# Hybrid decoder layer on eight cores: down projection's second pass reversed with four weight chunks kept, embedding products two steps behind their gate

## What was changed

The embedding product of a tile runs two steps after its gate product for every tile. In the down phase the second pass begins with the last four chunks of the first, still in the ring, and goes through the others from the 18th back to the first; a window takes 84 loads where it took 88. The matmuls are the same in number and shape.

```diff
-    GATE = (2, 4, 7, 10)
-    PLE = (3, 5, 8, 11)
+    GATE = (1, 4, 7, 10)
+    PLE = (3, 6, 9, 12)
...
-    NCU = 88
+    KEPT = NR // 2
+    NCU = 44 + NF + NF - KEPT
+
+    def down_chunk(pair, j):
+
+        if pair == 0:
+            return 44 + j
+        return 44 + NF - 1 - j if j < KEPT else 44 + NF + j - KEPT
+
+    def down_f(c):
+
+        return c - 44 if c < 44 + NF else NF - 1 - KEPT - (c - 44 - NF)
...
-        def down(w, f, pair):
-            ring_wait(pe, NCU * w + 44 + NF * pair + f)
+        def down(w, j, pair):
+            m = NCU * w + down_chunk(pair, j)
+            f = down_f(down_chunk(pair, j))
+            ring_wait(pe, m)
             pe.wait_ge(s_gt, NF * w + f + 1)
-            m = NCU * w + 44 + NF * pair + f
...
-                                    rhs=ring[m % NR][:, 512 * hf:512 * (hf + 1)], start=(f == 0), stop=(f == NF - 1))
-                    if f == NF - 1 and hf == 1:
+                                    rhs=ring[m % NR][:, 512 * hf:512 * (hf + 1)], start=(j == 0), stop=(j == NF - 1))
+                    if j == NF - 1 and hf == 1:
                         ins.then_inc(s_dn, 1)
-            if f < NF - 1:
+            if j < NF - 1:
                 ins.then_inc(s_wd, 1)
...
                 if uc >= 44:
-                    pair, f = divmod(uc - 44, NF)
-                    if f == NF - 1:
+
+                    if uc < 44 + NF - KEPT:
+                        pair, j = 0, uc - 44
+                    elif uc < 44 + NF:
+                        pair, j = 1, 44 + NF - 1 - uc
+                    else:
+                        pair, j = 1, uc - 44 - NF + KEPT
+                    if j == NF - 1:
                         sp.wait_ge(s_dn, 4 * uw + 2 * pair + 2)
                     else:
-                        sp.wait_ge(s_wd, (NF - 1) * (2 * uw + pair) + f + 1)
+                        sp.wait_ge(s_wd, (NF - 1) * (2 * uw + pair) + j + 1)
...
-            sp.dma_start(out=ring[m % NR][:], in_=tape[8 + (c if c < 66 else c - NF)]).then_inc(s_ring[m % NR], 16)
+            sp.dma_start(out=ring[m % NR][:], in_=tape[8 + (c if c < 44 else 44 + down_f(c))]).then_inc(s_ring[m % NR], 16)
...
-            for f in range(2 * NF):
+            for f in range(NCU - 44):
```

## The computation

```
h   = x @ W_in
mix = concat(dilated_attention(h), gated_mlp_by_chunks(h)) @ W_o
x   = LN1(alpha*x + mix)
a   = causal_dwconv3(x @ W_a)                       # width 2816 = 22 chunks of 128
x   = LN2(alpha*x + (gelu(a) * (x @ W_b)) @ W_down)
x   = LN3(alpha*x + sigmoid(x @ W_g + b_g) * (p @ W_p))
```

## The kernel as it stood

| what | value |
|---|---|
| median of 3 runs | 2131.35 us |
| profiled execution | 2123.09 us, span of its slowest core 2121.5 us |
| granted TensorE clock, mean of that core | 0.947 |
| PE busy | 1859.7 us (88%) |
| DVE busy | 1130.6 us (53%) |
| ACT busy | 905.3 us (43%) |
| DMA packets | 315.45 MB, mean 149 GB/s |
| chain that ended last: PE / DVE / DMA / ACT | 69% / 6% / 6% / 5% |

### Its profile

How to read it: one execution, slowest core, us unless ns; L and a number is a source line. 1 busy time by engine, 2 the same in 40 slices (tenths; PEclk the granted TensorE clock), 3 DMA queues, 4 the chain that set the end, 5 groups by cost and what they waited for, 6 DMA issues and landing times.

```text
span 2121.5 us, 36304 instructions; the slowest of 8 cores (2080.3 to 2121.5 us)
## 1 busy us (share of the span) xinstructions
PE 1859.7 (88%) x11353; PEld 941.9 (44%) x11504; DVE 1130.6 (53%) x1491; ACT 905.3 (43%) x1635; POOL 229.8 (11%) x482
## 2 busy tenths in 40 slices
PE   3699999848788989899899899999999999989993
PEld 1244444536566644344444444444444444444341
DVE  1635345325455556367457547637727736745635
ACT  1122222547678745245335425515515525434522
POOL 2212112310100010001010000100100100100001
PEclk9899999869879889999999999999999999999997
DMA  9546762894524053746656575584584584674560
GB/s 154 100 65 90 98 89 49 129 122 103 71 61 149 4 165 114 222 152 210 184 181 212 160 219 162 156 269 130 174 280 122 180 263 134 190 224 150 153 219 40
DMA packets 204070, 315.45 MB, mean 149 GB/s; under 512 B 67760, under 2 KB 84400, under 8 KB 202288
## 3 DMA queue, kind: packets, MB, share of 16 engines
q1 hardware_dynamic: 187968, 274.64, 43.2%
q0 software_dynamic: 15920, 38.48, 14.1%
HBM read 330.15 MB, written 43.38 MB: 176 GB/s over the span
## 4 chain that ended last, share of the span: by engine, by line
PE 69%; issue 7%; DVE 6%; DMA 6%; ACT 5%; SPq 3%; another core or an unknown queue 1%; POOL 1%; DVEq 0%; ACTq 0%; POOLq 0%
PE ps L486 21%; PE ps L496 12%; PE ps L306 7%; PE ps L444 5%; PE ps L302 5%; PE ps L462 4%; PE ps L422 4%; PE ps L381 3%; DMA ring<-tape 3%; PE ps L413 2%; PE ps L451 2%; ACT PT L645 2%; DMA wog<-tape 2%; DVE x L882 1%; PE ps L323 1%
## 5 line engine op out<-in xcount | busy, mean ns | idle before, releaser
L486 PE MATMUL ps<-CC,ring 128*128 128x512 bf16 x2752 | 626.8, 381 | 15.9 <-DVE x L900 8.7
L486 PEld LDWEIGHTS ps<-CC,ring 128*128 128x128 bf16 x2816 | 275.2, 98 | 339.2 <-issue 26.4
L496 PE MATMUL ps<-ring,gT 128*128 128x512 bf16 x1381 | 318.1, 389 | 31.6 <-DMA ring<-tape 29.8
L496 PEld LDWEIGHTS ps<-ring,gT 128*128 128x128 bf16 x1408 | 139.9, 100 | 207.2 <-issue 51.2
L955 DVE SCALAR_TENSOR_TENSOR cacc<-abuf,cw,cacc 128x512 f32<-128x512 f32 x176 | 132.1, 750 | 182.3 <-ACT cacc L714 181.7
L721 ACT ACTIVATE cacc<-cacc 128x512 f32<-128x512 f32 x176 | 110.9, 630 | 276.9 <-DVE cacc L958 276.9
L679 ACT ACTIVATE junk<-x,mvr 128x1024 bf16<-128x1024 f32 x96 | 109.6, 1141 | 255.4 <-POOL mvr L1065 255.4
L645 ACT ACTIVATE PT<-ps 128x1024 bf16<-128x1024 f32 (+1 forms) x172 | 167.6, 1011 | 96.7 <-PE ps L381 96.5
L849 DVE TENSOR_TENSOR PT<-PT,mLU 128x1024 bf16<-128x1024 bf16 (+1 forms) x172 | 118.6, 689 | 158.3 <-ACT PT L645 157.9
L711 ACT COPY abuf<-ps 128x512 f32<-128x512 f32 x176 | 102.5, 583 | 194.0 <-PE ps L486 193.5
L900 DVE SCALAR_TENSOR_TENSOR x<-x,ps 128x1024 f32<-128x1024 f32 x32 | 37.8, 1219 | 227.6 <-PE ps L496 227.6
(11 more groups left out here) (95 smaller groups left out, 1887.6 us busy)
## 6 DMA issues: line engine op xcount, KB each, us to landing
ring<-tape SPq DMA_DIRECT2D x704, 256.0 KB, 3.7
wog<-tape SPq DMA_DIRECT2D x112, 256.0 KB, 6.0
tape<-wch POOLq DMA_DIRECT2D x84, 256.0 KB, 15.1
x<-x SPq DMA_DIRECT2D x32, 512.0 KB, 6.0
out<-x SPq DMA_DIRECT2D x32, 512.0 KB, 3.9
XT<-xT POOLq DMA_DIRECT2D x8, 1024.0 KB, 23.0
VB<-vscr SPq DMA_DIRECT2D x16, 512.0 KB, 6.1
vscr<-vst SPq DMA_DIRECT2D x32, 128.0 KB, 7.2
```

The source lines that it names most:

```text
L486: ins = pe.matmul(ps[:, 2 * half + f % 2, :], lhsT=ring[m % NR][:, 128 * kc:128 * (kc + 1)], rhs=CC[:, kc, 512 * w:512 * (w + 1)], start=( ...
L496: ins = pe.matmul(ps[:, down_bank(tt) + hf, :], lhsT=gT[:, f, 128 * tt:128 * (tt + 1)], rhs=ring[m % NR][:, 512 * hf:512 * (hf + 1)], star ...
```

## Measured

Faster: a run takes 1.0% less time than it did.

The changed kernel takes 0.9898 of the time of the one before (95% interval 0.9869 to 0.9927), that is 21.7 us less (16 to 28). In some executions of either kernel the cores of one die run at a lower clock and take longer; these are left out of every ratio, and the others took 2107.9 and 2112.54 us, against 2131.2 to 2133.25 us before. The forecast was 2107 us.

What follows compares the result with a forecast made beforehand. The prediction took TensorE to set the pace in the up phase, stalling at the embedding product. Its terms, -35.5 + 14 - 3 = -24.5 us, gave 2107 us, 8 in 10 between 2095 and 2121.

Steps and rivals of the forecast that it cites:

- All of the embedding product's waits would go: Up phase: with two steps between gate and embedding product, all 35.5 us of TensorE's wait for the bias add goes.
- Part comes back at the gate's multiply: Next gate product or output projection waits for VectorE's gate multiply: 1 us at steps 10 and 13, 14 us over 7 windows.
- The strongest way to the other side: Gate multiply falls later; gate products and output projection wait 1.5 us or more at four places, 42 us; time 2138 us.
- The kept chunks bring nothing: Ring loads: 8 MB saved, but the wait comes about ten chunks into the first pass; 29.8 us of ring waits stay.
- lighter traffic: Ring waits: perhaps 3 us less from the saved loads.

## Review

### Why the prediction was right, and where its sizes were off

**The main cause.** The kernel became 1.0% faster (0.9898, interval 0.9869 to 0.9927) because the embedding product no longer waits for the gate's bias add. Before, the bias add stood in VectorE's queue behind the product gT of the same step, and TensorE, one step later, waited 1.4 to 2.1 us for it, 35.5 us in all. With the new steps alone, and the ring loads as before, the kernel took 0.9917 of the time before, and its phase of eight windows (from the first output projection to the end, mean of eight cores) took 1355.5 us, against 1376.9 us before and 1356.1 us for the full change.

**All of the embedding product's waits would go: right.** 35.5 us before, none after. The price of that term was read from the waits of the profile, and a spare step (3.45 us of matmuls) was more than the 1.4 to 2.1 us that each wait lasted.

**Part comes back at the gate's multiply: right in kind, too small in size.** VectorE multiplies the gate at the start of the step after the embedding product, and the next gate product (steps 4, 7 and 10) or the output projection (step 13) waits for it. The prediction charged 1 us at steps 10 and 13 and nothing at 4 and 7, 14 us in all; it measured 24.3 us on the slowest core (16.9 at the gate product, 7.4 at the output projection), in one window 0.55, 0.47, 1.51 and 1.24 us. The term that was missing is the time between two engines. The prediction laid the durations end to end, so that the matmuls start at the moment at which the multiply ends. In the profile they start later: by 0.44, 0.36, 0.52 and 0.25 us in that window, and by 10.0 us in all 27 places of that core. Without these 10.0 us the waits are 14.3 us, which is what was charged. The Trainium skill, in "Perfetto Trace Analysis", section "Summary: the profiler window per engine type", has semaphore propagation among what the reported window of VectorE leaves out; the trace agrees that a gap stands between the rows of the two engines, and no run here splits it into its parts. Nor does one show why it is 0.25 us ahead of the output projection and 0.35 to 0.54 us ahead of the gate product. The charge at step 13 should also have been for 6 windows and not 7, since the last window has no output projection after it.

**What was left out helped, and that is luck.** TensorE now comes to the output projection after its wait for the multiply, so the waits for W_o's chunks fell from 5.5 to 0.3 us on the slowest core: one wait hides another. With the multiply moved ahead of gT, 5.4 us of them came back on the slowest core. So the forecast of -24.5 us came near the measured -21.7 us (-28 to -16) partly because two things that it did not have stood against its 10 us too few at the multiply. The first is waits: the three terms measured on the slowest core are -35.5 + 24.3 - 5.2 = -16.4 us, and all waits of TensorE in the phase of eight windows, as a mean of eight cores, fell from 103.0 to 85.3 us, 17.7 us. The second is TensorE's busy time in that phase, which fell from 1249.9 to 1246.6 us. Together they are the 20.8 us by which the phase became shorter, to 0.2 us. The busy time is 1246.9 us with the new steps alone and 1249.9 us with the ring's half alone, so it goes with the steps; why it fell is open (the ends of matmuls are modelled).

**The strongest way to the other side did not come.** The prediction's worst case had VectorE's multiply so late that TensorE waits 1.5 us or more at all four places, 42 us in all. Two places reached 1.2 to 1.5 us, the other two 0.5 us. In the trace VectorE needs 9.02 us from its first convolution tap of two steps earlier to the end of the multiply, at step 7 as at step 10; but on the way to step 7 TensorE also has a transpose of 0.9 us to do, which gives VectorE that much more.

**The kept chunks bring nothing: right, and a half of the reason was missing.** With the ring's half of the change alone the kernel took 0.9992 of the time before (0.9979 to 1.0006). The prediction reasoned that the wait lies in the first pass, behind the gate's eight chunks, ahead of any saved load; it charged -3 us for lighter traffic, where the ring waits fell by 1.3 us as a mean of eight cores and not at all on the slowest (29.8 us before and after). With the gate's loads put off to the second pass the down phase runs 32 to 36 steps without a long wait, and the wait of 4 to 6.5 us comes at the first chunk behind those loads: its place is where they stand in the queue. What the reasoning missed is that a kept chunk is also a buffer held. While four of nine buffers wait to be used again, no load can be issued to them: the DMA share falls to 0.08 and 0.00 in two stretches of 2 us, where the kernel before has 1.02 and 0.92, and the loads come in a burst at 328 GB/s after it. The saved transfer time becomes idle time of the queue. Where a burst of other loads follows at once, keeping chunks went with longer waits: with the gate's loads late, keeping four took 36.0 us of ring waits, and keeping none 26.4 us, with window phases of 1371.9 and 1360.7 us.

The Trainium skill, in "DMA: Bandwidth & Descriptors", section "Specifications", gives about 358 GB/s as one core's limit from HBM. The trace does not bear that out as a bound: right behind the ring wait the slowest core of the changed kernel moved 387 GB/s in 4 us at a DMA share of 1.03, above that figure, while the longer bursts ran at 328 to 336 GB/s. What the other cores of the chip moved at the same moment is not known from these rows. Lighter traffic did not shorten the wait behind the eight chunks of the gate by a clear amount: the ring waits fell by 1.1 us with the ring's half alone, and with the new steps they are 0.9 us longer with four chunks kept than without (24.1 and 23.2 us).

**How firm.** The split between steps and ring is shown by both halves alone. That the 24 us are VectorE's order and not its load is shown by the multiply moved ahead of gT, in the 0.90 us in which VectorE waited for gelu: 0.9786 of the time before (0.9764 to 0.9809), no wait for the multiply left, window phase 1330.9 us. The two variants with late gate weights have intervals that overlap (0.9953 to 1.0022 and 0.9924 to 0.9973), so their order rests on the waits of eight cores each and on the window phases, of one execution each. That the idle queue is what makes the wait longer with four kept is argued from the rows of the DMA engines; no run kept one or two chunks. The variant with none kept waits 26.4 us for the ring, only 2.3 us more than the changed kernel, and its ratio is still 0.5% above it. Part of that is the clock: in the phase of eight windows its mean granted clock was 0.970 against 0.974 in the changed kernel, and TensorE was busy for 1250.5 us against 1246.6 us. The rest is open.

### What to carry to other kernels

When a wait on an in-order engine is taken away by more distance, look at the next operation in the same chain: it has its own place in that engine's queue, and lay it out with a gap between the end of one engine's work and the start of the other's (0.25 to 0.54 us in these traces; 27 such gaps made 10 us). Moving the operation within the queue, into a gap in which that engine waits for a third one, can be worth as much as moving the consumer (here 25 us beside 21 us of the window phase).

Before saving loads, find the wait and ask which loads stand ahead of it in the queue. Keeping tiles in a ring for reuse saves bytes, but takes buffers out of the lookahead for as long as they are held; here, with eight other loads right behind them, the ring waits were 36.0 us with four chunks kept and 26.4 us with none.

### What the runs showed of the hardware that was not expected

- Fewer bytes gave an idle queue and not an earlier finish: DMA share 0.00 in 1396 to 1398 us of the changed kernel, 0.92 to 1.02 in the same steps before, then 328 GB/s.
- From the end of a 128x1024 VectorE operation to the start of the first matmul that waited for it went 0.25 us in all 21 waits of the embedding product before, and ahead of the output projection after (1487.70 to 1487.95), but 0.35 to 0.54 us ahead of the gate product (1471.35 to 1471.87 is 0.52 us). At two of the four places this gap was most of the wait (0.44 of 0.55 us and 0.36 of 0.47 us).
- A 1.22 us operation put between the convolution and gT pushed gT back by almost nothing: from the end of the last convolution tap to the start of gT there were 0.90 us in the changed kernel (1468.63 to 1469.53) and 1.05 us with the multiply between (1452.18 to 1453.23).
- A ring wait mostly cost more than its own length. TensorE was busy right behind it, but its granted clock was 0.61 for 4 us and 0.96 for the next 4 us in the kernel before (1386 to 1394 us), 0.63 and then 1.00 in the changed one (1382 to 1390 us), and 0.50, the lower of the clock's two levels, for 4 us behind the wait of 4.04 us with late gate weights and none kept. Before the wait it was 1.00. The 136 matmuls behind the wait of the kernel before took 31.20 us, where at 3.45 us for 16, as in the up phase, they would take 29.3 us (an estimate). It was not so every time: behind a wait of 2.74 us on another core of the kernel before, and behind one of 3.78 us in the changed kernel, the 136 matmuls took 29.51 us.
- A core moved 387 GB/s for 4 us (1382 to 1386 us of the changed kernel, DMA share 1.03), and 286 GB/s in the next 4 us.
